# Two transformer blocks on one core: VectorE takes a recurrence's stage ahead of the step's modulation pieces

**Profiler page.** How to read it: one execution, slowest core, us unless ns; L and a number is a source line. 1 busy time by engine, 2 the same in 40 slices (tenths; PEclk the granted TensorE clock), 3 DMA queues, 4 the chain that set the end, 5 groups by cost and what they waited for, 6 DMA issues and landing times.

```text
span 2781.4 us, 36546 instructions
## 1 busy us (share of the span) xinstructions
PE 2680.0 (96%) x13470; PEld 2186.5 (79%) x13470; DVE 1877.2 (67%) x2133; ACT 1256.2 (45%) x1484; POOL 27.3 (1%) x17
## 2 busy tenths in 40 slices
PE   3899999998999999999989999999999999999998
PEld 2477888776788888888867888888888888888887
DVE  6778787987666666666675556555557666666667
ACT  2154544554444444444454544444554444444444
POOL 0000000000000000000000000000000000000000
PEclk9899999999999999999999999999999999999999
DMA  9989778776666666666645446665556666666664
GB/s 350 348 233 261 231 250 245 195 237 227 219 219 202 221 218 204 219 204 218 204 133 178 143 146 204 196 200 192 185 180 193 188 187 188 188 188 188 189 188 160
DMA packets 281416, 578.34 MB, mean 208 GB/s; under 512 B 19659, under 2 KB 20453, under 8 KB 280165
## 3 DMA queue, kind: packets, MB, share of 16 engines
q1 hardware_dynamic: 273492, 560.20, 64.4%
q10 hardware_dynamic: 7824, 16.78, 1.7%
HBM read 574.81 MB, written 2.10 MB: 207 GB/s over the span
## 4 chain that ended last, share of the span: by engine, by line
PE 87%; DVE 6%; DMA 4%; ACT 2%; issue 1%; SPq 0%; ACTq 0%; DVEq 0%
PE bank L476 27%; PE bank L477 26%; PE bank L481 26%; DMA early<-in_w_ada 3%; PE bank L758 3%; PE bank L755 3%; DVE acc L1968 1%; DVE w_lo L466 1%; DVE hg_t L1931 1%; DMA raw<-in_w_in 1%; PE bank L1169 0%; DVE gd_t L2326 0%; ACT w_hi L461 0%; DVE at_t L1931 0%; ACT hg_t L1323 0%
## 5 line engine op out<-in xcount | busy, mean ns | idle before, releaser
L466 DVE TENSOR_TENSOR w_lo<-raw,w_hi 128x1024 fp32r<-128x1024 f32 x860 | 1050.6, 1229 | 656.9 <-ACT w_hi L461 655.2
L461 ACT ACTIVATE w_hi<-raw 128x1024 fp32r<-128x1024 f32 x860 | 909.6, 1060 | 1196.5 <-PE bank L481 1043.5
L476 PE MATMUL bank<-w_hi,op_a_hi 128*128 128x512 f32 x2192 | 871.5, 398 | 1.7 <-issue 1.7
L477 PE MATMUL bank<-w_hi,op_a_lo 128*128 128x512 f32 x2192 | 857.3, 391 | 0.0
L481 PE MATMUL bank<-w_lo,op_a_hi 128*128 128x512 f32 x2192 | 587.3, 390 | 0.0
L476 PEld LDWEIGHTS bank<-w_hi,op_a_hi 128*128 128x128 f32 x2192 | 413.7, 189 | 91.0 <-issue 5.9
L481 PEld LDWEIGHTS bank<-w_lo,op_a_hi 128*128 128x128 f32 x2192 | 412.3, 188 | 86.8
L477 PEld LDWEIGHTS bank<-w_hi,op_a_lo 128*128 128x128 f32 x2192 | 413.8, 189 | 83.6 <-issue 1.2
L476 PE MATMUL bank<-w_hi,hid_hi 128*128 128x512 f32 x832 | 326.4, 392 | 0.0
L477 PE MATMUL bank<-w_hi,hid_lo 128*128 128x512 f32 x832 | 323.9, 389 | 0.0
L481 PE MATMUL bank<-w_lo,hid_hi 128*128 128x512 f32 x832 | 222.6, 389 | 0.0
(11 more groups left out here) (255 smaller groups left out, 1932.0 us busy)
## 6 DMA issues: line engine op xcount, KB each, us to landing
raw<-in_w_ff SPq DMA_DIRECT2D x256, 512.0 KB, 3.7
raw<-in_w_in SPq DMA_DIRECT2D x244, 512.0 KB, 4.6
raw<-in_ffn_w_up SPq DMA_DIRECT2D x176, 512.0 KB, 4.4
ada_raw<-in_w_ada SPq DMA_DIRECT2D x96, 512.0 KB, 6.2
raw<-in_ffn_w_down SPq DMA_DIRECT2D x88, 512.0 KB, 4.5
early<-in_w_ada SPq DMA_DIRECT2D x26, 1024.0 KB, 14.0
raw<-in_w_out SPq DMA_DIRECT2D x32, 512.0 KB, 5.1
ada_raw_f<-in_w_ada SPq DMA_DIRECT2D x32, 512.0 KB, 4.5
```

The costliest lines, as they stand in the source:

```text
L461: nc.scalar.activation(w_hi[:, gj % RAW], raw[:, j % RAW], ACT.Copy).then_inc(hi_ready, 1)
L466: nc.vector.tensor_tensor(w_lo[:, gj % RAW], raw[:, j % RAW], w_hi[:, gj % RAW].bitcast(F32), ALU.subtract).then_inc(lo_ready, 1)
L476: nc.tensor.matmul(where[:, t], hi(kt + k, tok), w_hi[:, s, k], start=first and k == 0, stop=False)
L477: nc.tensor.matmul(where[:, t], lo(kt + k, tok), w_hi[:, s, k], start=False, stop=False)
```

**Old kernel.**

- time, median of 3: 2782.54 us
- profiled execution, its time: 2783.23 us
- its span: 2781.4 us
- granted TensorE clock, mean: 0.987
- TensorE (PE) busy: 2680.0 us, 96%
- VectorE (DVE) busy: 1877.2 us, 67%
- ScalarE (ACT) busy: 1256.2 us, 45%
- PE busy between 200 and 240 us: 37.87 of 40 us
- PE busy between 440 and 480 us: 37.97 of 40 us, granted clock 0.91

**Computes.**

```python
c_act = silu(c)
mod = c_act @ w_ada + b_ada                     # 2048 x 12288
sh_m, sc_m, gt_m, sh_f, sc_f, gt_f = split(mod, 6)
h = rmsnorm(x, pre_mix_norm) * (1 + sc_m) + sh_m
proj = h @ w_in
o_hg = hgrn2_group(proj[..., :HG_COLS], ...)    # recurrence "hg", 8 heads
o_gdn = gdn_group(proj[..., HG_COLS:], ...)     # recurrence "gdn", 8 heads
y = concatenate([o_hg, o_gdn]) @ w_out
x = x + gt_m * rmsnorm(y, post_mix_norm)
h = rmsnorm(x, pre_ffn_norm) * (1 + sc_f) + sh_f
```

**Patch.** In the loop over the steps the recurrence's stage (`next(stage, None)`) comes ahead of the modulation pieces of the step, and `add_out`, which adds the later w_out chunks, ahead of them too. The remainder of the weight piece stays first. No other engine's program changes.

```diff
             for n in range(STEPS):
                 if n + 2 >= EARLY_DONE:
                     split_lo(dve, 0, n + 2, n + 2)
-                for k in ADA_AT[n]:
-                    add_woven_ada(k)
                 c = n - GEMM["out"] - 5
                 if c >= 16 and c % 4 == 0:
                     add_out(c // 4)
                 next(stage, None)
+                for k in ADA_AT[n]:
+                    add_woven_ada(k)
                 if n in (STEPS - 9, STEPS - 5, STEPS - 1):
                     c = (n - STEPS + 9) // 4
                     dve.wait_ge(sq_part, c + 1)
```

**Effect.** Slower: a run takes 0.53% more time than it did.

The changed kernel is slower: 2797.79 us, median of 5 (2796.37 to 2798.20), against 2782.54 us before (median of 5, 2778.86 to 2782.95). The ratio is 1.0053, with a 95% interval of 1.0042 to 1.0064.

The account below looks back on a forecast made before the run. The prediction took TensorE to bound the stretch in which the change acts. From 2782.5 us it took off 0.7 us for earlier recurrence results and added 1 us for later loads: 2783 us, range 2777.5 to 2790.

Parts of the forecast that it names:

- That little could be won: TensorE's waits from 180 to 600 us total 8.0 us; earlier recurrence results give back under 1 us, entered as 0.7 us.
- How late the loads become: In the load queue, modulation loads and weight loads behind them start 0.7 to 2.5 us later in steps having both.
- That ScalarE would absorb it: ScalarE absorbs most of the later loads, with up to four pieces rounded ahead for TensorE; 1 us entered as loss.
- The strongest way to the other side: In some 10 dense steps the later load costs TensorE 0.8 us each, giving 2791 us; slower by over 0.2%: chance 0.17.

**Why the prediction was wrong.**

**The outcome and its cause.** The prediction was no change, 2783 us; the kernel takes 2797.79 us, 1.0053 of the time before (1.0042 to 1.0064). The cause is the load queue. Modulation loads and weight loads are issued in one order, and a modulation load waits for VectorE to have added an earlier piece. In the 33rd step of each gdn group, one of the two groups of heads of the second recurrence, VectorE's stage begins with a wait for a product of TensorE. With the modulation pieces behind it, VectorE waits (4.22 us in the first group, 2.05 us in the second) and then adds them, the modulation load waits for that, and the two weight loads behind it start later: 3.37 us after TensorE's product instead of 0.19 us ahead of it in the first group, 3.67 us after it instead of 0.84 us in the second. ScalarE rounds the late weight before it comes to the recurrence's sums, and TensorE waits for these. With the new order in these two steps alone the ratio is 1.0044; with the new order in all the other steps it is 1.0004; with the new order everywhere but the modulation loads in a queue of their own it is 1.0000 (0.9990 to 1.0011); with the old order and only the weight load held back, nearly as long, it is 1.0032 (1.0018 to 1.0045).

**That little could be won: held.** The prediction said that TensorE's waits in the stretch come to 8.0 us and that hardly one of them has a modulation piece ahead of the stage that ends it. In the changed kernel one wait of TensorE went, the 0.84 us for ScalarE at 608 us, and no other of the stretch became shorter; in its place TensorE waits 0.87 us for a rounded weight at 653 us, which it does not do in the kernel before. That is all the new order gave. With the modulation loads in a queue of their own the time is that of the kernel before; no run shows what the order is worth there by itself, as none had the old order with that queue.

**How late the loads become: this step failed first.** The prediction said that the loads start later by the length of a stage, 0.7 to 2.5 us. It counted the work of the stage and not its wait. In the 33rd step of the first group the stage is 0.69 us of work behind 4.22 us of waiting, which the two pieces, 2.6 us, had for the most part filled in the kernel before. The loads came 3.6 us later against TensorE's product (3.37 + 0.19), and 2.8 us later in the second group (3.67 - 0.84).

**That ScalarE would absorb it: this step failed too, and it is the term that was mis-sized.** The prediction put 1 us for all that reaches TensorE, and argued with the pieces that are rounded ahead, that is, with TensorE's supply of weights; the execution became 15 us longer. In the gdn groups TensorE did not run out of weights. It waited for the recurrence, and the recurrence's sums stand in ScalarE's program behind the rounding of the late weight: ScalarE waited 8.27 us for the load against 3.51 us before, and TensorE's last transposes waited 3.71 us against 0.71 us in the first group and 4.34 us against 2.03 us in the second. A third wait, of 2.41 us at 275.43 us in the doubling levels of the first group, is new and ends in the same way on ScalarE, which at 273.83 us had waited 4.28 us for a weight load just ahead of the copy that TensorE needed. The profile had this in view before: ahead of that 2.03 us wait ScalarE had idled 4.41 us for a weight load. The prediction read this row as a sign that VectorE's order does not matter there, while it also says that the wait ends on a weight load, so that a later load can lengthen it. The Trainium skill says in "TensorE: Matmul & The Clock Gate", section "Architectural detail: the array is 16× 32×32, not 1× 128×128", that ScalarE's queue is strictly first in, first out; by that rule the free time of ScalarE, 55% of the span, is no slack for what stands behind a late load. The trace agrees: the late weight is rounded from 323.17 us and the sums begin at 324.13 us, right behind it.

**The clock: left out.** More than half of the loss is no wait. In the two profiles the same 13470 matmuls kept TensorE busy 8.6 us longer, of the 14.8 us by which the span grew. If ten us at a granted clock of 0.83 count as 1.7 us lost, the stretches of ten us from 160 to 660 us add up to 12.1 us lost, against 5.1 us before, with 0.83 where TensorE had just waited 2.41 us, 0.83 in the ten us that follow the wait of 3.71 us and 0.67 in those that hold the wait of 4.34 us. Not all of it stands at a wait: from 300 to 310 us, with TensorE busy all the time, the clock was 0.70, and these ten us follow 32 matmuls of one column each; in the kernel before it was 0.86 and 0.97 around the same matmuls. The clock also differs between executions of one kernel (24 of the kernel before took 2776.98 to 2792.04 us, at means of 0.989 to 0.984), so one profile of each gives its share only roughly. The prediction priced a wait by its length alone.

**The strongest way to the other side** was the later load in the queue, 2791 us, with 0.8 us in each of ten steps. The mechanism was right, the size and the place were not: three waits, of 2.41, 3.71 and 4.34 us, carry most of it, and with the clock it came to 15 us and not 8. For a mechanism whose rows were there, 0.17 for a slower kernel was a low chance.

**What to carry to other kernels.**

Before work is moved behind another piece of work, look at what that other piece waits for: work that fills a wait is free where it stands, and on the other side of it all that hangs on it comes later by that wait. Then follow everything that is released by the moved work, a queue above all, since a load that waits in a shared queue holds every load behind it, and an engine that takes its program in order passes the delay on to work that has nothing to do with that load. The sum for a new wait of TensorE should have a second term for the clock; here TensorE's busy time grew by 8.6 us and its idle time by 6.2 us.

**What the runs showed of the hardware that was not expected.**

**A queue of its own removes nearly all of ScalarE's waits for w_in, and the time is that of the kernel before.** With the new order and the modulation loads issued by GpSimd, ScalarE's waits for these loads were 0.9 us between 180 and 620 us, against 122.3 us in the changed kernel and 105.2 us in the kernel before, yet the time was 2783.51 us against 2782.41 us. Most of these waits had not been binding: without them TensorE's waits up to 618 us were 3.1 us shorter than in the kernel before, and behind that TensorE waited 3.28 us for a weight of w_out at 641 us, where the kernel before has no wait. The Trainium skill says in "DMA: Bandwidth & Descriptors", section "Issuing engines are not separate DMA queues", that issuing from several engines saves only the time to initiate a transfer, "which is usually small relative to the DMA itself". Here the initiating queue also carries waits on VectorE, of up to 9.8 us each in the changed kernel, and to take them away from the weight loads was worth the whole 0.5% that the change had cost.

**A clock loss in a stretch that no kernel changed.** From the first transpose of the feed-forward to that of the attention the program is the same, but it took 776.5 to 776.7 us in one profile each of the changed kernel, of the one with the new order in two steps alone and of the one with the old order and a load held back, and 773.9 us in one profile each of the other three. TensorE has a gap there in every kernel, with a wait of 7.53 us in it, which ends at 1429.45 us in the kernel before and at 1441.40 us in the changed one. Ten us that begin 0.55 us behind that end in the kernel before, and ten that begin 1.40 us ahead of it in the changed one (busy us of TensorE, its weight loads, VectorE, ScalarE and GpSimd, then the granted clock, the DMA share and GB/s):

```profile
1430.00:1440.00 10.00, 8.31 (x38) 7.07 (x37) 7.66 (x16) 6.64 (x17) 0.00 (x0) 0.81 0.01 2
```

```profile
1440.00:1450.00 10.00, 6.90 (x24) 5.85 (x25) 7.66 (x15) 6.53 (x17) 0.00 (x0) 0.50 0.01 2
```

In the changed kernel the clock was at its lower level (1.2 GHz) for all of these ten us, at 0.96 in the ten ahead of them and at 0.86 in the ten behind; that is 6.8 us lost against full clock. In the kernel before it was 0.85 from 1420 us, 0.81 from 1430 us and full from 1440 us on, 3.4 us lost. The stretch takes 2.8 us longer. This comes on top of 13.3 us (579.0 against 565.7 us) from TensorE's first transposes of the projected chunks to the feed-forward; these first transposes, 1.3 us earlier in the changed kernel, take some of it back (13.3 + 2.8 - 1.3 = 14.8, the growth of the span). Why the lower level lasts longer when the same gap comes 12 us later is open: no run moved the gap alone.
